# Up projection of a gated MLP as seven block products in place of eight, with weight sums on VectorE and GpSimd and the down tiles run between the products

**Profiler page.** How to read it: one execution, slowest core, us unless ns; L and a number is a source line. 1 busy time by engine, 2 the same in 40 slices (tenths; PEclk the granted TensorE clock), 3 DMA queues, 4 the chain that set the end, 5 groups by cost and what they waited for, 6 DMA issues and landing times.

```text
span 1497.6 us, 25089 instructions; the slowest of 8 cores (1489.2 to 1497.6 us)
## 1 busy us (share of the span) xinstructions
PE 1444.9 (96%) x10115; PEld 876.2 (59%) x10115; DVE 705.9 (47%) x1005; ACT 464.1 (31%) x805; POOL 69.9 (5%) x97
## 2 busy tenths in 40 slices
PE   5899999999999999999999999999999999999996
PEld 2344444576687666666644566664466665446655
DVE  2166467545564474444432344442234544224477
ACT  3266441688862222222200122220012221002244
POOL 1122110000000000000000000000000000000000
PEclk9999999999999999999999999999999999999999
DMA  9977223206039045234244435233535233445206
GB/s 218 185 184 206 50 61 59 57 2 142 2 142 152 19 70 100 57 66 89 43 84 78 92 68 102 43 61 66 113 69 102 57 62 65 80 87 102 57 1 225
DMA packets 44115, 131.72 MB, mean 88 GB/s; under 512 B 3809, under 2 KB 13026, under 8 KB 43874
## 3 DMA queue, kind: packets, MB, share of 16 engines
q0 software_dynamic: 23856, 90.44, 33.0%
q1 hardware_dynamic: 19858, 38.63, 8.2%
q10 hardware_dynamic: 288, 1.05, 0.4%
HBM read 212.16 MB, written 8.39 MB: 147 GB/s over the span
## 4 chain that ended last, share of the span: by engine, by line
PE 87%; DMA 5%; DVE 4%; issue 2%; ACT 1%; DVEq 0%; POOL 0%; SPq 0%; ACTq 0%; POOLq 0%
PE psum L916 41%; PE psum L951 17%; PE psum L562 8%; PE psum L892 6%; PE psum L649 4%; PE psum L629 3%; PE psum L973 3%; DMA arena<-win 2%; PE psum L818 2%; DMA arena<-xT_own 1%; DMA arena<-rope 1%; PE psum L687 1%; PE psum L521 1%; PE psum L500 1%; DVE arena L1334 1%
## 5 line engine op out<-in xcount | busy, mean ns | idle before, releaser
L916 PE MATMUL psum<-arena 128*128 128x344 bf16 x4224 | 617.6, 308 | 1.9 <-DVE arena L1599 1.9
L916 PEld LDWEIGHTS psum<-arena 128*128 128x128 bf16 x4224 | 410.2, 97 | 208.8 <-issue 2.2
L1236 ACT ACTIVATE arena<-psum,arena 128x1026 f32<-128x1026 f32 x88 | 106.4, 1210 | 720.8 <-PE psum L916 720.8
L1596 DVE SCALAR_TENSOR_TENSOR arena<-psum,arena 128x1026 f32<-128x1026 f32 x88 | 113.2, 1286 | 330.5 <-ACT arena L1236 330.5
L951 PE MATMUL psum<-arena 128*128 128x512 bf16 x1152 | 249.6, 379 | 3.3 <-DVE arena L1614 3.3
L951 PEld LDWEIGHTS psum<-arena 128*128 128x128 bf16 x1152 | 112.5, 98 | 139.5 <-issue 4.7
L562 PE MATMUL psum<-arena 128*128 128x512 bf16 (+1 forms) x864 | 192.5, 379 | 1.2 <-DMA arena<-win 1.2
L1614 DVE TENSOR_TENSOR arena<-psum,arena 128x512 f32<-128x512 f32 x96 | 66.2, 692 | 172.3 <-PE psum L951 172.3
L562 PEld LDWEIGHTS psum<-arena 128*128 128x128 bf16 (+1 forms) x864 | 81.7, 97 | 94.8 <-issue 1.7
L1161 ACT ACTIVATE arena<-psum 128x1024 bf16<-128x1024 f32 x128 | 129.4, 1024 | 20.7 <-PE psum L629 14.8
L1599 DVE SCALAR_TENSOR_TENSOR arena<-psum,arena 128x1026 f32<-128x1026 f32 x88 | 113.2, 1287 | 9.6 <-DVE arena L1596 0.5
(11 more groups left out here) (148 smaller groups left out, 918.7 us busy)
## 6 DMA issues: line engine op xcount, KB each, us to landing
arena<-wup POOLq DMA_DIRECT2D x22, 2048.0 KB, 14.3
arena<-wdn POOLq DMA_DIRECT2D x12, 1536.0 KB, 10.7
arena<-xT_nat SPq DMA_DIRECT2D x16, 513.0 KB, 11.6
arena<-win POOLq DMA_DIRECT2D x4, 2048.0 KB, 22.2
arena<-xT_oth SPq DMA_DIRECT2D x16, 512.0 KB, 4.9
arena<-wout POOLq DMA_DIRECT2D x4, 2048.0 KB, 21.1
arena<-xT_own SPq DMA_DIRECT2D x14, 513.0 KB, 9.7
arena<-rope SPq DMA_DIRECT2D x34, 128.0 KB, 4.2
```

What stands on the lines that cost most here:

```text
L916: m = e.matmul(ps(3 * gv + wi, 344), w[:, k, 2 * (c % 2) + gv, :], u2T[:, k, c0:c0 + 344], start=k == 0, stop=k == 15)
L1236: e.activation(tmp3[gv], pf3[:, :, 1:343], AF.Identity, bias=cb[:, ch:ch + 1], scale=cw[:, 3 * ch + 1:3 * ch + 2]).then_inc(s_ct, 1)
L1596: e.scalar_tensor_tensor(tmp3[gv], pf3[:, :, 0:342], cw[:, 3 * ch:3 * ch + 1], tmp3[gv], ALU.mult, ALU.add).then_inc(s_cv, 1)
```

**Starting point.**

- time, median of 3 executions: 1500.28 us (1498.92 to 1545.67)
- time of the profiled execution: 1499.57 us
- span of its slowest core: 1497.6 us
- spans of the eight cores: 1489.2 to 1497.6 us
- TensorE matmul busy: 1444.9 us (96%)
- TensorE weight load busy: 876.2 us (59%)
- VectorE busy: 705.9 us (47%)
- ScalarE busy: 464.1 us (31%)
- GpSimd busy: 69.9 us (5%)
- up products (line 916): 4224 matmuls, 617.6 us busy
- down tiles (line 951): 1152 matmuls, 249.6 us busy
- granted TensorE clock, mean: 0.996 to 0.997

**Task.**

```python
# one layer; D_MODEL = 2048, D_FF = 5632, x is (4, 2048, 2048)
u = rmsnorm(h, norm1_g)
...                                   # input projection, attention and Fourier groups, output projection into h
u2 = rmsnorm(h, norm2_g)
up = jnp.einsum('bsd,df->bsf', u2, w_up)             # (B, S, 2*D_FF)
up = depthwise_conv_centred(up, conv_w, conv_b)      # hp[0:S]*w[0] + hp[1:S+1]*w[1] + hp[2:S+2]*w[2] + b
gate, val = up[..., :D_FF], up[..., D_FF:]
h = h + jnp.einsum('bsf,fd->bsd', jax.nn.silu(gate) * val, w_down)
return rmsnorm(h, final_g)
```

**Modification.** For chunks 1 to 43 the up projection is taken as a product of 2 by 2 blocks: tokens in two halves of 514 (1 and 2), input channels in two halves of eight blocks, and outputs as gate and value. Its four quadrants ("11" is the gate of the first half, "12" its value, "21" and "22" those of the second) are made from seven products m1 to m7 in Winograd's form. Each product takes 16 matmuls of 258 tokens, eight blocks of input channels by two pieces of the half. Token sums S1 to S4 are made once, in bf16. Weight sums are made for each chunk, in bf16: T1 and T2 by VectorE, the difference for m7 and T4 by GpSimd. Products of one group of banks are summed in PSUM where the signs allow it, and VectorE makes the other sums of quadrants in f32 in SBUF, from which the convolution reads. Chunk 0 is taken with eight products, as 128 matmuls of 258 tokens. The convolution now goes by quadrant, in pieces of 512 tokens. The down projection goes over blocks of 4, 8, 8, 8, 8 chunks, whose 160 tiles run between the products of the block that follows, and a last block of 8. Up weights come in loads of 1 MB for one chunk into two buffers, down weights in loads of up to 0.5 MB.

```diff
-FFB = [(0, 12), (12, 12), (24, 12), (36, 8)]
+BLOCKS = [(0, 4), (4, 8), (12, 8), (20, 8), (28, 8), (36, 8)]
...
+PRODUCTS = ("m1", "m6", "m7", "m5", "m2", "m3", "m4")
+QUADS = ("11", "12", "21", "22")
...
+FIRST_PLACES = (2, 3, 4, 5, 5)
+def _down_plan():
+    plan = {c: [] for c in range(NCH)}
+    n = 0
+    for b in range(1, len(BLOCKS)):
+        c0, size = BLOCKS[b]
+        counts = [4] * size if b < len(BLOCKS) - 1 else [5, 5, 5, 5, 5, 5, 2, 0]
+        for i, count in enumerate(counts):
+            for place in sorted((DOWN_PLACES if i else FIRST_PLACES)[:count]):
+                plan[c0 + i].append((place, n))
+                n += 1
+    assert n == N_DOWN
+    return plan
+DOWN_PLAN = _down_plan()
...
-        tmp3 = [t_[:, 0:1026].rearrange("p (w c) -> p w c", c=342) for t_ in tmps]
-        tmp2 = [t_.rearrange("p (s c) -> p s c", c=514)[:, :, 0:512] for t_ in tmps]
-        sg2 = sg.rearrange("p (s c) -> p s c", c=512)
+        u_a = [[u2T[:, 8 * j:8 * j + 8, 514 * i:514 * i + 514] for j in range(2)] for i in range(2)]
+        t_a = [at(R_A + 32896 + i * 8224, 8224, BF16, "p (k t) -> p k t", t=514) for i in range(3)]
+        S1, S2, S4 = t_a
+        S3 = u_a[1][0]
+        up_w = [at(R_SLOT + 32768 + i * 8192, 8192, BF16, "p (q k c) -> p q k c", q=4, c=128) for i in range(2)]
+        T1, T2, T4 = (at(R_SLOT + i * 2048, 2048, BF16, "p (k c) -> p k c", c=128) for i in range(3))
+        down_w = [at(R_SLOT + 8192 + i * 4096, 4096, BF16, "p (j c) -> p j c", c=256) for i in range(2)]
+        last_w = [at(R_SLOT + off, 8192, BF16, "p (j c) -> p j c", c=512) for off in (8192, 32768, 40960, 0)]
+        gate, value = (at(R_SLOT + 16384 + i * 4096, 4096, F32, "p (h t) -> p h t", h=2) for i in range(2))
+        m1s = [at(R_SLOT + 24576 + i * 2064, 2064, F32, "p (s c) -> p s c", c=258) for i in range(2)]
+        u2s = at(R_SLOT + 28704, 2064, F32, "p (s c) -> p s c", c=258)
+        ws = at(R_A + 57568, 2064, F32, "p (s c) -> p s c", c=258)
...
+            def product(g, tokens, weights, first, last):
+                for k in range(8):
+                    for h in range(2):
+                        m = e.matmul(group(g)[:, h, :], weights[:, k, :], tokens[:, k, 256 * h:256 * h + 258],
+                                     start=first and k == 0, stop=last and k == 7, skip_group_check=True)
+                m.then_inc(s_m, 1)
+            def down_tile(n):
+                load = n // 4
+                cbase, nch = BLOCKS[n // 32]
+                if n % 4 == 0:
+                    e.wait_ge(d_dn[load % 2], 16 * (load // 2 + 1))
+                if n % 32 == 0:
+                    e.wait_ge(s_act, 2 * (cbase + nch))
+                if n >= 2:
+                    e.wait_ge(s_dh, n - 1)
+                w = down_w[load % 2]
+                c0, t0 = 128 * (n // 2 % 2), 512 * (n % 2)
+                for j in range(nch):
+                    m = e.matmul(ps(6 + n % 2), w[:, j, c0:c0 + 128], actT[:, act_slot(cbase + j), t0:t0 + 512],
+                                 start=j == 0, stop=j == nch - 1)
+                m.then_inc(s_dn, 1)
+            for c in range(1, NCH):
+                w = up_w[c % 2]
+                e.wait_ge(d_up[c % 2], 16 * (c // 2 + 1))
+                e.wait_ge(s_cv, conv_value(c - 1, "11"))
+                product(0, u_a[0][0], w[:, 0], True, False)
+                for n in down_at(c, 0):
+                    down_tile(n)
+                if c == 1:
+                    e.wait_ge(s_ts, 2)
+                    e.wait_ge(s_cv, conv_value(0, "12"))
+                else:
+                    e.wait_ge(s_quad, sum_value(c - 1, "12"))
+                e.wait_ge(s_tv, 2 * c)
+                product(1, S2, T2, True, False)
+                if c == 1:
+                    e.wait_ge(s_ts, 3)
+                    e.wait_ge(s_cv, conv_value(0, "21"))
+                else:
+                    e.wait_ge(s_quad, sum_value(c - 1, "21"))
+                e.wait_ge(s_tp, 2 * c - 1)
+                product(2, S3, w[:, 1], True, False)
+                for n in down_at(c, 2):
+                    down_tile(n)
+                e.wait_ge(s_u2s, c)
+                product(1, S1, T1, False, False)
+                for n in down_at(c, 3):
+                    down_tile(n)
+                e.wait_ge(s_m1, c)
+                product(0, u_a[0][1], w[:, 2], False, True)
+                for n in down_at(c, 4):
+                    down_tile(n)
+                if c == 1:
+                    e.wait_ge(s_ts, 4)
+                e.wait_ge(s_quad, sum_value(c, "22"))
+                product(1, S4, w[:, 3], False, True)
+                for n in down_at(c, 5):
+                    down_tile(n)
+                e.wait_ge(s_ws, c)
+                e.wait_ge(s_tp, 2 * c)
...
+            def tap(c, quad):
+                ch = quad_channel(c, quad)
+                if c:
+                    e.wait_ge(s_act, 2 * (c - 1) + int(quad[0]))
+                e.activation(quad_dst(quad), quad_src(c, quad)[:, :, 1:257], AF.Identity, bias=cb[:, ch:ch + 1],
+                             scale=cw[:, 3 * ch + 1:3 * ch + 2]).then_inc(s_ct, 1)
+            def silu(c, quad):
+                e.wait_ge(s_cv, conv_value(c, quad))
+                e.activation(quad_dst(quad), quad_dst(quad), AF.Silu).then_inc(s_sg, 1)
...
+            for c in range(1, NCH):
+                if c > 1:
+                    silu(c - 1, "11")
+                    e.wait_ge(s_quad, sum_value(c - 1, "21"))
+                    tap(c - 1, "21")
+                e.wait_ge(s_m, product_value(c, "m1"))
+                if c > 2:
+                    e.wait_ge(s_cv, conv_value(c - 2, "12"))
+                e.activation(m1s[c % 2], group(0), AF.Copy).then_inc(s_m1, 1)
+                if c > 1:
+                    silu(c - 1, "21")
+                e.wait_ge(s_quad, sum_value(c, "22"))
+                tap(c, "22")
+                e.wait_ge(s_m, product_value(c, "m2"))
+                tap(c, "11")
+                e.wait_ge(s_quad, sum_value(c, "12"))
+                tap(c, "12")
+            silu(NCH - 1, "11")
+            e.wait_ge(s_quad, sum_value(NCH - 1, "21"))
+            tap(NCH - 1, "21")
+            silu(NCH - 1, "21")
...
+            def weight_sums(c):
+                w = up_w[c % 2]
+                e.wait_ge(d_up[c % 2], 16 * (c // 2 + 1))
+                if c > 1:
+                    e.wait_ge(s_m, product_value(c - 1, "m5"))
+                e.tensor_tensor(T1, w[:, 1], w[:, 0], ALU.subtract).then_inc(s_tv, 1)
+                e.wait_ge(s_tv, 2 * c - 1)
+                if c > 1:
+                    e.wait_ge(s_tp, 2 * (c - 1))
+                e.tensor_tensor(T2, w[:, 3], T1, ALU.subtract).then_inc(s_tv, 1)
+            weight_sums(1)
...
+            def conv(c, quad):
+                ch = quad_channel(c, quad)
+                src, dst = quad_src(c, quad), quad_dst(quad)
+                e.wait_ge(s_ct, tap_value(c, quad))
+                e.scalar_tensor_tensor(dst, src[:, :, 0:256], cw[:, 3 * ch:3 * ch + 1], dst, ALU.mult,
+                                       ALU.add).then_inc(s_cv, 1)
+                e.wait_ge(s_cv, conv_value(c, quad) - 1)
+                e.scalar_tensor_tensor(dst, src[:, :, 2:258], cw[:, 3 * ch + 2:3 * ch + 3], dst, ALU.mult,
+                                       ALU.add).then_inc(s_cv, 1)
+            def gated(c, i):
+                e.wait_ge(s_cv, conv_value(c, f"{i + 1}2"))
+                e.wait_ge(s_sg, 2 * c + i + 1)
+                e.tensor_tensor(actT[:, act_slot(c), 512 * i:512 * i + 512], value[:, i], gate[:, i],
                                 ALU.mult).then_inc(s_act, 1)
...
+            e.wait_ge(s_u2, U2_VALUE[(2, 15)])
+            e.tensor_tensor(S1, u_a[1][0], u_a[1][1], ALU.add).then_inc(s_ts, 1)
+            e.wait_ge(s_ts, 1)
+            e.tensor_tensor(S2, S1, u_a[0][0], ALU.subtract).then_inc(s_ts, 1)
+            conv(0, "11")
+            conv(0, "12")
+            gated(0, 0)
+            e.wait_ge(s_m, product_value(0, "21"))
+            e.tensor_tensor(S3, u_a[0][0], u_a[1][0], ALU.subtract).then_inc(s_ts, 1)
+            conv(0, "21")
+            conv(0, "22")
+            e.tensor_tensor(S4, u_a[0][1], S2, ALU.subtract).then_inc(s_ts, 1)
+            for c in range(1, NCH):
+                if c > 1:
+                    e.wait_ge(s_m, product_value(c - 1, "m4"))
+                    e.tensor_tensor(u2s, group(2), u2s, ALU.add).then_inc(s_quad, 1)
+                    conv(c - 1, "12")
+                    gated(c - 1, 0)
+                    down_adds(c - 1, 5)
+                    conv(c - 1, "21")
+                down_adds(c, 0)
+                e.wait_ge(s_m, product_value(c, "m6"))
+                e.wait_ge(s_m1, c)
+                if c > 1:
+                    e.wait_ge(s_cv, conv_value(c - 1, "21"))
+                e.tensor_tensor(u2s, group(1), m1s[c % 2], ALU.add).then_inc(s_u2s, 1)
+                gated(c - 1, 1)
```

(167 more changed lines are left out.)

109 lines of the change are left out of this document (29 added, 80 removed).

**Outcome.** The kernel now needs 3.0% more time.

The changed kernel takes 1545.62 us (median), the kernel before 1499.99 us in the same series: a ratio of 1.0302, 95% interval 1.0282 to 1.0322. It is 3% slower. Some executions of most kernels here, the kernel before among them, had the cores of one die at a lower clock; all ratios leave them out, and where two times are given for a kernel, they are those of its two undisturbed executions.

A forecast was written before the change was run, and what follows sets the result against it. TensorE was taken to bound the kernel where the change acts; 1500 - 71 saved on up matmuls + 36 of waits gave 1465 us, lowered to 1460 since waits may overlap, 8 times in 10 between 1435 and 1505.

The forecast's parts named there:

- An up matmul of 258 tokens costs 110.5 ns, and 71 us leave TensorE's path: TensorE, up projection: 4,224 up matmuls costing 617.6 us become 4,944 of 258 tokens at about 110.5 ns, 546 us.
- VectorE needs 16.5 to 17.5 us for a chunk: VectorE, each chunk: taps, gate products, quadrant sums, down adds and two weight sums, 15 to 16 us plus gaps between dependent ones.
- GpSimd's two sums, some 3 us each, fit beside this: GpSimd, each chunk: two weight sums of 1,024, sized from 0.84 us for 256, run beside VectorE's work without added time.
- VectorE slowed while GpSimd works: VectorE sets the pace: 21.5 us per chunk in the last 32 adds 70 us, about 1530; slower by over 2%: 0.12.
- Waits of 28 us and 8 us at the start: TensorE waits: 2 us per chunk in three, 1.5 in eight, 0.3 in 32, together 28; 8 for token sums at the start.
- The 36 us: Time added to the kernel: 28 us of TensorE's waits over the chunks and 8 us at the start for token sums.

**Why the prediction was wrong.**

The prediction was 1460 us (1435 to 1505), with 0.12 for slower by over 2%; measured were 1545.6, a ratio of 1.030. The main cause of the slower kernel is that GpSimd's two weight sums of each chunk hold VectorE up: while GpSimd works from SBUF, an instruction of VectorE with both operands in SBUF makes next to no headway. VectorE's second weight sum (T2 in the diff) took 2.55 us on average in place of 0.68, and one outer tap of the convolution in each chunk 2.35 in place of 0.75. With the two sums moved to VectorE and nothing else changed the kernel took 1478.6 us, a ratio of 0.983; with the sums moved and idle sums of the same shape put on GpSimd at the old places it took 1547 and 1549 us; with the idle sums started beside instructions that read PSUM, 1480.1 us.

Point by point:

- *An up matmul of 258 tokens costs 110.5 ns, and 71 us leave TensorE's path.* Right. Runs of 32 with no wait took 3.55 us, 111 ns each. From the first up matmul to the last down tiles the kernel before took 872.3 us; with 781.7 us for chunks 1 to 43 without waits, and 19.0 us that chunk 0 took (5 of them waits, as many as the kernel before had in all of this stretch), the changed one would have taken 801, 71 less. It took 917.
- *VectorE needs 16.5 to 17.5 us for a chunk.* Near, for a VectorE that nobody holds, and in part by luck: with all four weight sums on it chunks 6 to 11 took 16.8 to 17.1 us, with VectorE busy for 14.7 to 15.2 of them. The prediction had two weight sums at up to 1.22 us each; here there were four, at 0.69. Wrong for the kernel as changed, where chunks 6 to 11 took 19.1 to 22.4, with VectorE busy for 16.9 to 18.0.
- *GpSimd's two sums, some 3 us each, fit beside this.* This is the step that failed. They were counted against GpSimd's own time, of which there was plenty (2.12 us each, in a chunk of 19.7), and not against VectorE's. They cost VectorE 3.6 us in every chunk, and in chunks 1 to 11, where TensorE's own work is 12.4 to 15.8 us, nothing covers them. The prediction did name this way, VectorE slowed while GpSimd works, as the strongest to the other side, but priced it as a new pace of 21.5 us in the last 32 chunks, with a chance of 0.12. The plain chunks there kept to 19.7 us; of the 116 us lost 64 came in the first 11 chunks and most of the rest at the starts of blocks.
- *Waits of 28 us and 8 us at the start.* The 36 us were 116. Moving the sums alone took this to 45 (826.8 us for chunks 1 to 43 in place of 898.0), so that 71 of the 80 us that the forecast lacked hang on GpSimd's sums, directly or through what follows.
- *Nothing was said of block starts.* The first down tile of a block needs the product of gate and value of the chunk that was just computed, and in that chunk TensorE has no tile of the block before to run meanwhile. With the tiles a chunk later and nothing else changed the kernel took 1519 and 1520 us, a ratio of 1.010; on top of the moved sums it was worth 15 us (1463.4 us, 0.973). This could have been read from the diff.
- *Nothing was said of the clock.* In the changed kernel 78.5 us of chunks 1 to 43 ran at 1.2 GHz, always behind waits of TensorE of 1 to 5 us; in the same stretch of the kernel before there were none. With matmuls that nobody reads put into the waits 20.5 us were left, and the kernel took 1537.1 us, a ratio of 1.022: the clock is worth at least some 12 us, and the waits alone keep the kernel above the one before.

With the sums moved and the tiles a chunk later the kernel took 1463.4 us, near the 1460 forecast: the gain on TensorE was sized rightly, and what lay beside it was not.

The trace of the kernel before already had the price of the failed step, in a group that the rows did not take up. VectorE's products of line 1334 have both operands in SBUF. Of the 32 of this shape 27 took 0.41 to 0.42 us and five 0.95, and all five had begun while one of GpSimd's products of line 1686 was at work; two that had begun ahead of GpSimd kept their 0.42. The group, with its mean of 499 ns, and the timeline of one of the five (0.95 us, merged with the next of 0.41, which ran after GpSimd's end):

```profile
L1334 DVE TENSOR_TENSOR arena<-arena 128x256 f32<-128x256 f32 x32 | 14.7, 499 | 0.0
...
120.14 1.04 POOL L1686 TENSOR_TENSOR arena<-arena 128x256 f32<-128x256 f32 x1 [3.82 <-DMA arena<-rope]
120.51 1.28 DVE L1334 TENSOR_TENSOR arena<-arena 128x256 f32<-128x256 f32 x2
```

The Trainium skill has this hold, in "SBUF — State Buffer", section "SBUF: two separate sides": GpSimd and VectorE share a pair of ports to SBUF that one instruction keeps for its whole length, and a VectorE instruction with two SBUF inputs needs it beside a GpSimd one that reads SBUF. The traces agree, with 2.65 us for a sum of 0.68 beside GpSimd, and 0.68 to 0.75 for those with an operand in PSUM.

**What to carry to other kernels.**

Work given to GpSimd is priced twice: by its own time, and by each VectorE instruction with both operands in SBUF that meets it (here 2.1 us of GpSimd held one of 0.7 us for about 2 us more, and taking the work back to VectorE moved the ratio from 1.030 to 0.983). If GpSimd must do it, start it where VectorE reads PSUM, and look for two instructions of one shape with different means, or for one group whose single times fall into two sizes, in the trace that you have before the change. When work of TensorE is cut, count the time of the next engine in each stretch by itself, and follow the first user of each block's results: here each wait of 4.0 to 4.6 us there came with 3.4 to 6.8 us at half clock.

**What the runs showed of the hardware.**

- The hold goes both ways and by who comes first. With GpSimd 0.02 us ahead, VectorE's sum ended 0.56 us after GpSimd's; with VectorE 0.04 us ahead, it kept its 0.69 us and GpSimd's sum took 2.40 us in place of 1.9.
- It is a matter of which operands meet, not of how busy GpSimd is: two idle sums a chunk cost nothing (1480.1 against 1478.6 us) or some 70 us (1547 and 1549), by their place alone. An instruction with one tensor operand can be held as well: on the slowest core of the kernel before, one of the products of line 1297 (1024 columns, f32 to bf16, SBUF to SBUF) began while GpSimd was at work and took 1.21 us in place of 0.75.
- VectorE adds 1024 columns of bf16 from SBUF to SBUF in 0.68 us, where the same columns with one operand in PSUM had taken 1.22 us before. GpSimd needs 2.12 us for them.
- The granted clock fell to 1.2 GHz within chunk 8 of the changed kernel, in which TensorE waited for 3.3 us in several pieces (21.0 us long, 3.4 of them at 1.2 GHz); chunk 7, with 3.3 us of the same waits, kept 2.4 GHz throughout and took 19.7 us. What decides between them these runs don't show.
